# The second norm's root moved behind the gate and up products, in a decoder step on one Trainium2 core

## The diff under test

The norm's factor rstd is one number per token, a column here, so it commutes with the products. The new kernel builds the seven blocks from x * gain alone (ScalarE's `gained`, one tile per output slot) and applies rstd in two places: to the four quarters of each gate and up pair's gate product ahead of the Silu (`times_rstd`, from PSUM), and to the sum of the down projection's four quarters in place of the up side's factor (three VectorE operations per tile in the last quarter, a copy in place of the addition in the first). The first half of the blocks is begun during the last output slot; column sums, root and broadcast stand inside and behind unit 0. GpSimd no longer makes the lows of B11. T1 is now written over another quarter of X2, each x tile goes to DRAM on its own, and the x that is read back for the residual goes to a place of its own (xback) in the last quarter. The core of the diff, with buffer addresses and unchanged helpers cut:

```diff
@@ -332,7 +344,7 @@
         def moving_of(c, ks):
             lo, hi = X2[:, ks, :, :], X2[:, slice(ks.start + HALF_K, ks.stop + HALF_K), :, :]
-            return {B11: lo[:, :, 0, :], T2: lo[:, :, 0, :], T1: lo[:, :, 0, :], T3: lo[:, :, 1, :],
+            return {B11: lo[:, :, 0, :], T2: lo[:, :, 0, :], T1: lo[:, :, 1, :], T3: lo[:, :, 1, :],
                     B21: hi[:, :, 0, :], T4: hi[:, :, 0, :], B22: hi[:, :, 1, :]}[c]
...
+            def keep_x(o):
+                sp.wait_ge(psum_read, G_OUT + o + 1)
+                sp.dma_start(x_keep[:, o * NT:(o + 1) * NT], xsum[:, o % 2, :]).then_inc(x2_kept[o % 2], 16)
...
             sp.dma_start(fraw[0][:, :, :], f_columns(0, 0)).then_inc(ff_in, 16)
+            for o in range(2):
+                keep_x(o)
             for o in range(5, KT):
                 slot(S_OUT + o, (S_OUT + o) % 2, columns(wout_v, o * P))
-                if o % 4 == 1 and o > 5:
-                    keep_x(o // 4 - 2)
...
+                keep_x(o - 3)
+            for o in range(KT - 3, KT):
+                keep_x(o)
+            sp.wait_ge(mc_low, 4 * (LOWS.index(T1) + 1))
+            sp.wait_ge(mc_made, 16)
             sp.dma_start(fraw[1][:, :, :], f_columns(1, 0)).then_inc(raw_in[1], 16)
...
             for t in range(2, N_DOWN):
-                if t < 6:
-                    g = t - 2
-                    sp.dma_start(X3[:, 4 * g:4 * g + 4, :].rearrange("p k n -> p (k n)"),
+                down_weights(t)
+                g = t - (NQ - 1) * KT - 2
+                if 0 <= g < 4:
+                    sp.wait_ge(prod_done, MADE + (NQ - 1) * KT)
+                    sp.dma_start(xback[:, 4 * g:4 * g + 4, :].rearrange("p k n -> p (k n)"),
                                  x_keep[:, 4 * g * NT:(4 * g + 4) * NT]).then_inc(x_back[g], 16)
-                down_weights(t)
                 q, o = divmod(t - 2, KT)
                 if q < NQ - 1 and o < SPAN:
@@ -793,17 +811,10 @@
                 for j in range(2):
                     low(2 * i + (S_OUT + j), (S_OUT + j) % 2)
-            for g in range(4):
-                pool.wait_ge(mc_high, g + 1)
-                pool.wait_ge(xn_ready, KT + 2 * g + 2)
-                ks = slice(2 * g, 2 * g + 2)
-                nc.gpsimd.tensor_tensor(MC[B11][:, 1, ks, :], X2[:, ks, 0, :], MC[B11][:, 0, ks, :].bitcast(F32),
-                                        ALU.subtract).then_inc(mc_first, 1)
...
             mm(S_OUT, G_OUT, 1, gate=attention_in, banks=0)
             mm(S_OUT + 1, G_OUT + 1, 0, banks=1)
-            with pe.Fori(1, KT // 2) as i:
+            with pe.Fori(1, KT // 2 - 1) as i:
                 mm(2 * i + S_OUT, 2 * i + G_OUT, 1, banks=0)
                 mm(2 * i + (S_OUT + 1), 2 * i + (G_OUT + 1), 0, banks=1)
-            pe.wait_ge(psum_read, G_FF)
-            column_sums(1)
-            spread_rstd(1)
+            mm(S_FF - 2, G_FF - 2, 1, banks=0)
+            mm(S_FF - 1, G_FF - 1, 0, banks=1, half=half_done)
...
             def unit(pp, uu):
...
+                    if first and i in (0, 3):
+                        pe.wait_ge(psum_read, G_FF - 1 if i == 0 else G_FF)
+                    if first and i == 5:
+                        column_sums(1)
@@ -1247,10 +1263,7 @@
                     out = PS[:, BANK[i], 0:HALF]
                     for k in range(HALF_K):
                         if first and k % 2 == 0:
-                            if i == 0:
-                                pe.wait_ge(mc_first, k // 2 + 1)
-                            else:
-                                pe.wait_ge(mc_low, 4 * (i - 1) + k // 2 + 1)
+                            pe.wait_ge(mc_low, 4 * LOWS.index(i) + k // 2 + 1)
                         for w, h in ((0, 0), (0, 1), (1, 0)):
...
-            for uu in range(BODY):
+            unit(0, 0)
+            spread_rstd(1)
+            for uu in range(1, BODY):
                 unit(0, uu)
...
-                x = X2[:, f, :, :].rearrange("p a n -> p (a n)") if m == 1 else X3[:, f, :]
-                nc.scalar.activation(squares(m)[0][:, f % 2, :], x, ACT.Square).then_inc(sq_ready, 1)
+                x = xsum[:, f % 2, :] if m == 1 else X3[:, f, :]
+                nc.scalar.activation(squares(m, f)[0], x, ACT.Square).then_inc(sq_ready, 1)
...
+            def take_c11(pp, uu):
+                act.wait_ge(prod_done, pp * (BODY * PRODUCTS) + (PRODUCTS * uu + 3))
+                if is_number(pp, 0) and uu == 0:
+                    act.wait_ge(col_summed, 1)
+                else:
+                    act.wait_ge(h_kept, pp * 32 + 16 * (uu // 2))
+                nc.scalar.activation(sg[:, 0, 0, :], PS[:, BANK[2], 0:HALF], ACT.Copy).then_inc(c11_copied, 1)
             def gate(pp, uu, m, t):
-                if (m, t) == (0, 0):
-                    act.wait_ge(prod_done, pp * (BODY * PRODUCTS) + (PRODUCTS * uu + 3))
-                    if not (is_number(pp, 0) and uu == 0):
-                        act.wait_ge(h_kept, pp * 32 + 16 * (uu // 2))
-                    src = PS[:, BANK[2], 0:HALF]
-                else:
-                    ready, src = {(1, 1): (c22_ready, u3), (1, 0): (c21_ready, s1), (0, 1): (c12_ready, u2)}[m, t]
-                    act.wait_ge(ready, pp * BODY + (uu + 1))
-                    src = src[:, :]
-                nc.scalar.activation(sg[:, m, t, :], src, ACT.Silu).then_inc(sg_ready, 1)
+                n = {(0, 0): 1, (1, 1): 2, (1, 0): 3, (0, 1): 4}[m, t]
+                act.wait_ge(g_scaled, pp * 8 + (4 * (uu // 2) + n))
+                nc.scalar.activation(sg[:, m, t, :], sg[:, m, t, :], ACT.Silu).then_inc(sg_ready, 1)
+            def gained(f):
+                act.wait_ge(x_back[f // 4], 16)
+                nc.scalar.activation(X2[:, f, :, :].rearrange("p a n -> p (a n)"), xsum[:, f % 2, :], ACT.Copy,
+                                     scale=gains[:, 1, f:f + 1]).then_inc(xn_ready, 1)
...
-                act.wait_ge(psum_read, G_OUT + o + 1)
-                square(1, o)
-            root(1)
+                if o < KT - 1:
+                    act.wait_ge(psum_read, G_OUT + o + 1)
+                    gained(o)
+                    square(1, o)
...
-                if c == T4:
+                if c == B11:
+                    act.wait_ge(half_done, 1)
+                elif c in (B21, T3, T1):
+                    act.wait_ge(slot_done, S_FF)
+                elif c == T4:
                     act.wait_ge(prod_done, 3)
...
-            for c in (B11, B21, T3, T2):
-                for g in range(4):
-                    moving_high(c, g)
+            for g in range(4):
+                moving_high(B11, g)
+            for g in range(3):
+                moving_high(T2, g)
+            act.wait_ge(psum_read, G_FF)
+            gained(KT - 1)
+            square(1, KT - 1)
+            moving_high(T2, 3)
+            for g in range(4):
+                moving_high(B21, g)
             first_product(0, 0)
+            for g in range(4):
+                moving_high(T3, g)
             weight_high(0, 0, 4)
             for g in range(4):
                 moving_high(T1, g)
             weight_high(0, 0, 5)
             for g in range(4):
                 moving_high(T4, g)
-            gate(0, 0, 0, 0)
             for g in range(4):
                 moving_high(B22, g)
+            take_c11(0, 0)
             weight_high(0, 0, 6)
+            root(1)
@@ -1656,7 +1699,9 @@
                     if i == 4:
                         first_product(pp, uu)
                     if i == 6 and uu % 2 == 0:
-                        gate(pp, uu, 0, 0)
+                        take_c11(pp, uu)
+                    if i == 1 and uu % 2:
+                        gate(*was, 0, 0)
                     weight_high(pp, uu, i)
@@ -2128,6 +2173,20 @@
             def take_c12(pp, uu):
                 dve.wait_ge(c21_ready, pp * BODY + (uu + 1))
                 v.tensor_tensor(u2[:, :], made(pp, uu, 6), u2[:, :], ALU.add).then_inc(c12_ready, 1)
+            def times_rstd(pp, uu, m, t):
+                n = {(0, 0): 1, (1, 1): 2, (1, 0): 3, (0, 1): 4}[m, t]
+                if n == 1:
+                    dve.wait_ge(c11_copied, pp * 2 + (uu // 2 + 1))
+                    c = sg[:, 0, 0, :]
+                else:
+                    ready, c = ((c22_ready, u3), (c21_ready, s1), (c12_ready, u2))[n - 2]
+                    dve.wait_ge(ready, pp * BODY + (uu + 1))
+                    c = c[:, :]
+                    if not (is_number(pp, 0) and uu == 0):
+                        dve.wait_ge(h_kept, pp * 32 + 16 * (uu // 2))
+                v.tensor_tensor(sg[:, m, t, :], c, rstd[:, t * HALF:(t + 1) * HALF], ALU.mult).then_inc(g_scaled, 1)
...
-            for o in range(KT):
+            def residual(o):
                 if o % 4 == 0:
                     dve.wait_ge(x_back[o // 4], 16)
                 dve.wait_ge(slot_done, S_OUT + o + 1)
-                v.tensor_tensor(X2[:, o, :, :], X2[:, o, :, :], pair(G_OUT + o), ALU.add).then_inc(psum_read, 1)
```

(152 more changed lines are left out.)

63 lines of the change are left out of this document (22 added, 41 removed).

## The program it belongs to

```python
x = x + jnp.concatenate([y_pool, y_attn], axis=-1) @ w_out
h2 = rmsnorm(x, g_ffn)          # x * rsqrt(mean(x*x) + EPS) * g
x = x + (jax.nn.silu(h2 @ w_gate) * (h2 @ w_up)) @ w_down
y = rmsnorm(x, g_final)
```

## Where the time went without the edit

| what | value |
|---|---|
| median of three executions | 3045.44 us (3041.55 to 3045.44) |
| the profiled execution, own time | 3044.38 us |
| its span in the profile | 3042.7 us |
| PE (TensorE matmul) busy | 2931.6 us, 96% |
| DVE (VectorE) busy | 1725.2 us, 57% |
| ACT (ScalarE) busy | 920.6 us, 30% |
| POOL (GpSimd) busy | 369.7 us, 12% |
| matmuls of the 44 units (L1255) | 7392, 991.1 us busy, 23.1 us idle just before them |
| matmuls of the down projection (L1283) | 4224, 564.4 us busy, 3.8 us idle just before them |

### Its profile

How to read it: one execution, slowest core, us unless ns; L and a number is a source line. 1 busy time by engine, 2 the same in 40 slices (tenths; PEclk the granted TensorE clock), 3 DMA queues, 4 the chain that set the end, 5 groups by cost and what they waited for, 6 DMA issues and landing times.

```text
span 3042.7 us, 58044 instructions
## 1 busy us (share of the span) xinstructions
PE 2931.6 (96%) x23629; PEld 2772.8 (91%) x23629; DVE 1725.2 (57%) x2255; ACT 920.6 (30%) x1306; POOL 369.7 (12%) x153
## 2 busy tenths in 40 slices
PE   6999899999999998998899999999999999999998
PEld 5999379999977776998899999999999999999997
DVE  4556359789554444015877777777777643333234
ACT  4222212111144444112433333333333322212122
POOL 4333323333200001332000000000000000000000
PEclk9999999999999999998899999999999999999999
DMA  6322224333399998531232332323233263433332
GB/s 214 83 69 69 82 76 106 106 83 93 106 338 399 405 403 320 167 114 45 91 119 99 121 103 95 121 98 118 98 108 112 94 212 90 120 100 110 90 85 83
DMA packets 399866, 421.92 MB, mean 139 GB/s; under 512 B 12008, under 2 KB 351321, under 8 KB 397201
## 3 DMA queue, kind: packets, MB, share of 16 engines
q1 hardware_dynamic: 385221, 407.89, 40.9%
q10 hardware_dynamic: 12436, 7.62, 0.8%
q0 software_dynamic: 2048, 4.20, 0.5%
HBM read 384.83 MB, written 35.06 MB: 138 GB/s over the span
## 4 chain that ended last, share of the span: by engine, by line
PE 78%; DMA 4%; DVE 2%; SPq 1%; issue 1%; ACT 0%; DVEq 0%; ACTq 0%
PE PS L1255 32%; PE PS L818 20%; PE PS L1283 18%; DMA kpage<-in_cache_k 3%; PE PS L1078 3%; PE PS L1105 1%; PE PS L1139 1%; DVE MC L2196 0%; PE PS L1099 0%; PE PS L1163 0%; PE PS L1066 0%; PE PS L1119 0%; DVE X L2171 0%; PE PS L1045 0%; SPq L586 0%
## 5 line engine op out<-in xcount | busy, mean ns | idle before, releaser
L1255 PE MATMUL PS<-MC,hl 128*128 128x288 f32 x7392 | 991.1, 296 | 23.1 <-DVE MC L2196 10.1
L1255 PEld LDWEIGHTS PS<-MC,hl 128*128 128x128 f32 x7392 | 989.7, 190 | 24.5 <-issue 14.7
L1283 PE MATMUL PS<-GHL,w2hl 128*128 128x288 f32 x4224 | 564.4, 296 | 3.8 <-DVE GHL L2268 3.8
L1283 PEld LDWEIGHTS PS<-GHL,w2hl 128*128 128x128 f32 x4224 | 563.3, 189 | 4.8 <-DVE GHL L2268 4.8
L818 PE MATMUL PS<-HH,wh 128*128 128x288 f32 (+1 forms) x2112 | 462.7, 301 | 15.3 <-DVE HL L1777 4.5
L818 PE MATMUL PS<-HH,wl 128*128 128x288 f32 (+1 forms) x2112 | 454.0, 297 | 0.0
L818 PE MATMUL PS<-HL,wh 128*128 128x288 f32 (+1 forms) x2112 | 453.6, 297 | 0.0
L1583 ACT ACTIVATE hl<-fraw 128x1024 fp32r<-128x1024 f32 x264 | 280.0, 1061 | 483.6 <-PE PS L1255 350.9
L2097 DVE TENSOR_TENSOR hl<-fraw,hl 128x1024 fp32r<-128x1024 f32 x264 | 330.6, 1252 | 124.6 <-ACT hl L1583 120.6
L736 POOL TENSOR_TENSOR wl<-raw,wh 128x2048 fp32r<-128x2048 f32 x66 | 303.9, 4605 | 613.8 <-ACT wh L1309 600.0
L818 PEld LDWEIGHTS PS<-HH,wh 128*128 128x128 f32 (+1 forms) x2112 | 339.5, 188 | 26.6 <-issue 9.7
(11 more groups left out here) (199 smaller groups left out, 2286.0 us busy)
## 6 DMA issues: line engine op xcount, KB each, us to landing
kpage<-in_cache_k SPq DMA_DIRECT2D x128, 512.0 KB, 7.5
vpage<-in_cache_v SPq DMA_DIRECT2D x128, 512.0 KB, 7.2
raw<-in_w_in SPq DMA_DIRECT2D x50, 1024.0 KB, 5.7
fraw<-in_w_gate SPq DMA_DIRECT2D x22, 2048.0 KB, 8.1
fraw<-in_w_up SPq DMA_DIRECT2D x22, 2048.0 KB, 8.1
w2raw<-in_w_down SPq DMA_DIRECT2D x64, 704.0 KB, 4.8
raw<-in_w_out SPq DMA_DIRECT2D x16, 1024.0 KB, 6.0
h_keep<-sg SPq DMA_DIRECT2D x22, 576.0 KB, 2.8
```

The lines of the kernel that those rows point to most:

```text
L1255: last = nc.tensor.matmul(out, weights[:, w, k * P:(k + 1) * P], MC[i][:, h, k, :], start=(i in (0, 1, 3, 4) and k == 0 and w + h == 0), s ...
L1283: last = nc.tensor.matmul(pair(t)[:, n, :], w2hl[t % 2][:, w, f * P:(f + 1) * P], GHL[q % 2][:, h, f, n * HALF:(n + 1) * HALF], start=(f = ...
```

## On the chip

The changed kernel takes 3025.15 us (median of 7 executions), the kernel before 3044.23 us (median of 7). Predicted were 3027 us. One of the seven executions took 3008.55 us; single ones that lie 13 to 17 us under their median occur with the kernel before too (3032.35 and 3029.18 us in later series), no trace shows where they save it, and the medians do not rest on them. The profiled execution took 3025.72 us, with a span of 3023.9 us, against 3044.38 us and 3042.7 us before.

The account below looks back on a forecast made before the run. TensorE was taken to bound the kernel, starving behind VectorE where the change acts. From 3045.4 us, 20 saved before unit 1 and 1.6 added at the end gave 3027 us, range 3021 to 3034.

Parts of the forecast that it names:

- 20 us less in the stretch: Last output slot's end to unit 1's start: 62.9 us before, about 41 to 44 after, 19 to 22 us saved.
- TensorE starves there behind VectorE: Behind the last output slot: TensorE does only unit 0 in 62.9 us, and about 40 us are lost.
- the norm and the scalings: Between last output slot and unit 1: the change takes the norm and its 16 scalings off TensorE's path.
- The late weight load: Ahead of unit 1: one of the losses making up about 40 us; now starts after T4's sums, no longer ends last.
- up to about 31 us: VectorE behind the last slot: 27 block operations at 0.68 us, three weight lows at 1.2 us, and small sums.
- small sums: VectorE behind the last slot: unsized remainder beside block operations and weight lows, within up to about 31 us.
- The last product: Behind VectorE's work of up to about 31 us, ahead of unit 1: takes 3.2 us.
- the 4.5 us of weight sums, scalings and weight low: Ahead of unit 1: two weight sums, two scalings of 0.46 us and one weight low, another 4.5 us.
- The broadcast of rstd: After the last product, ahead of unit 1: takes 2.7 us, from the profile rows of the kernel before.
- product and broadcast would run at the lower level: Last product and broadcast before unit 1: a seam still broken by waits may lower the clock, a few us more.
- The strongest way to a slower result: In the units: new scalings between weight lows make TensorE wait 40 us, giving 3067 us; slower by over 0.2%: chance 0.04.
- Three chained operations for the last tile: Kernel's end: the last tile costs three chained operations where one of 0.75 us stood, about 1.6 us more.

## Review

### Why the prediction was right, and which terms were off

The kernel fell by 19 us, from 3044.2 to 3025.2, where 3027 had been forecast within 3021 to 3034. The main cause of the gain: between the last output slot and the second unit of the feed-forward part TensorE depends on VectorE's blocks, and the change took about 17 us of VectorE's operations out of that stretch (51.4 to 34.5 us busy) and ended VectorE's wait of 6.6 us for the second unit's raw weights, so that the second unit starts 39.8 us behind the slot and not 62.8.

**How near the number came, and why.** The mechanism held, but the number is nearer than its terms. The prediction summed 20 us less in the stretch and 1.6 more at the end, 18.4 less. The two profiled executions differ by 18.8 us: the stretch gave 23.0, and against it stand 1.5 us ahead of the slot's end, 0.8 in the units, 0.1 in the down projection and 1.7 behind it. The 1.5 us are scatter and not the change, as far as seven traces can show: the slot ended between 1417.8 and 1422.3 us in them, whichever version ran. That they and the slower start of the units fell against the larger gain is luck.

**VectorE bounds the stretch.** The prediction said that TensorE starves there behind VectorE. Right. With 16 scalings of the old size put back on VectorE as idle work, whose results nothing used, 11.8 us of it made the stretch 10.8 us longer and the kernel 9.6 us slower. With the block work of the last slot held until the slot's end the stretch was 6.5 us longer and the kernel 4.8 us slower. The scalings are the largest part of the gain, the early blocks the second.

**What the title of the change names is worth least.** The prediction set down "the norm and the scalings" together. They are not alike. With column sums, root and broadcast alone put back behind the slot the kernel took 3025.08 us, the same time, and the stretch grew by 1.9 us, of which the next 26 us gave 1.7 back, at a mean granted clock of 1.00 and not 0.88. The norm costs VectorE's order 7.5 us behind the slot and 5.5 us where it stands now, in front of the second unit: 2.98 of these are a wait for the broadcast of rstd ahead of a weight sum that does not use it. Whether that sum could be made during the wait was not tried. Deferring the norm pays because blocks can then be built without its result: that lets ScalarE do the gain within the slots and the first blocks begin there. With the norm where it was and only its factor applied later, the whole gain stayed.

**The late weight load.** The prediction had it as one of the losses, no longer last after the change. Right: with the second unit's raw weights loaded earlier and nothing else changed, the kernel before took 3037.8 us, 7.5 us less, and the stretch was 6.7 us shorter. In the changed kernel the load is issued at 1443.6 us, as T4's sums end, and the loads of that stretch land 8.0 to 9.7 us behind their issue, so by 1453.3 us, ahead of the first weight sum at 1457.9. What a late load would cost in the new order was not measured.

**The account.** From 62.8 us the early load takes 6.7, to 56.1 (each step read from one trace). The new order with scalings, norm and early blocks all put back stands at 59.8 us: 3.7 us are given back, 2.7 of them by the four lows of B11 (0.68 us each) that VectorE took from GpSimd, by their count and not by a run; about 1 us has no owner. Taking the three parts out again gives 20.0 us, to 39.8. With the three parts put back the kernel's time was that of the kernel before (ratio 0.9995, 0.9977 to 1.0014), although its stretch was still 3.0 us shorter; the longer end below makes up for 1.7 us of that, and the rest is within the interval.

**The sum's terms.** VectorE was to be done with unit 0 "up to about 31 us" behind the slot: measured 30.7 (1453.05 - 1422.34). That it came so near is luck in its parts. The prediction named 27 block operations at 0.68 us and three weight lows at 1.2, which is 22 us, and left 9 us to "small sums". In the trace 33 block operations start behind the slot's end, about 4 us more, and all else (small operations, residual and squares' sum, 1.8 us idle) comes to about 5 us, 4 less. The pace itself was right: 8 lows in a row took 5.43 us, 0.67 us apart. By the Trainium skill (Vector Engine (DVE) Microarchitecture Reference, Measured stream behaviour on trn2), ops in a row cost 1.0417 ns per column and some 75 ns each, measured there on integer streams; an estimate by it for 576 columns is 675 ns, and this trace agrees for float32. The last product was to take 3.2 us and took 3.5 behind its weight low (1453.05 to 1456.57); the 4.5 us of weight sums, scalings and weight low ahead of the second unit took 4.2 (1457.86 to 1462.09). The broadcast of rstd was the term most off in size: 2.7 us had been taken from the row of the kernel before, where it ran in a broken stretch; here it took 1.41 us, behind 8.2 us of unbroken matmuls. So the stretch shrank by 23.0 us where 19 to 22 were forecast.

**The clock.** The prediction feared that product and broadcast would run at the lower level. They did not: the granted clock over the stretch rose from 0.73 to 0.86 of full speed, as waits went away. During the broadcast it was 1.00 (2.4 GHz) and not 0.50 (1.2 GHz) as before, and the same ten small products took 1.41 us in place of 2.69. The column sums, behind a wait of 4.3 us, still had 0.50 and took 2.17 us. With the waits gone TensorE stands still for 17.6 us less in the stretch, and its products take 5.5 us less.

**The scalings in the units.** The strongest way to a slower result was that the 88 new scalings of 0.45 us, between the weight lows, show up as waits of TensorE, with 3067 us. They do not: TensorE is busy for all of a 240 us stretch in both kernels, with 1811 matmuls, and VectorE's busy time in it goes from 174.1 to 185.1 us. From the second unit's start to the down projection 961.5 us pass (2423.67 - 1462.14), 960.7 before; the 0.8 us more come in the first 26 us, in which the mean granted clock was 0.88 and not 0.92.

**The tail.** Three chained operations for the last tile were to cost 1.6 us. In the trace VectorE needs 0.75, 0.75 and 0.76 us there, and TensorE waits 3.96 us for the last squares' sum where it had waited 2.38: 1.6 us, as forecast. Not forecast was that TensorE's column sums behind the longer wait take 2.17 us at a granted clock of 0.50, in place of 1.26 at 1.00; the part from the broadcast to the end then took 24.5 us against 25.3. From the down projection's last product to the end it is 31.9 us against 30.1, 1.7 us more before rounding.

The Trainium skill (Perfetto Trace Analysis, Optimization Strategy) says to look for the gaps of the engine one optimizes for within the regime of interest, and to determine what is blocking it there. This stretch bears that out: over the whole kernel VectorE was busy for only 57% of the time, and in the 62.8 us that counted for 51.4.

### What to carry to other kernels

When a norm's factor commutes with the product behind it, look at what its absence allows (work that can begin before the statistic is known), not at the statistic's own latency: here moving the chain of sums, root and broadcast was worth 1.9 us of stretch and nothing in the kernel's time, while dropping the scalings was worth 10.8 us and beginning the blocks early 6.5. Price a move out of a stage boundary by counting the operations of the engine that feeds the matmuls there, each at its pace in a row, and see that the next stage has idle time for what is added: the 88 scalings of 0.45 us cost nothing amid the units, while 1.6 us at the kernel's end were paid in full. A load that waits for "all done" where its buffer is free earlier is a gain of its own (6.7 us of stretch and 7.5 us of time here), to be had without the rest. And where two versions are compared up to the start of a stage, look at the granted clock behind that point too: behind a wait of 4.3 us it was 0.88 over the next 26 us and behind one of 0.7 us 1.00, which is 13 matmuls or 1.7 us.

### What the runs showed of the hardware that was not expected

A long gap on TensorE is no measure of what filling it is worth. With the norm's column sums, root and broadcast put back behind the last slot, TensorE stood 4.6 us and 1.2 us around the column sums and did not begin unit 0 until 10.7 us behind the slot, at no cost to the time, as VectorE's string was the longer one.

Small products on TensorE take nearly twice as long at the lower level of its clock. The ten of the broadcast took 2.69 us at a granted clock of 0.50 (behind waits) and 1.41 us at 1.00 (behind 8.2 us of matmuls), the ten of the column sums 2.17 us at 0.50 and 1.26 us at 1.00. A row taken over from another place in the kernel has to come from one at the same level. The length of the wait alone does not tell which it is: at the kernel's end, behind a wait of 3.96 us, the column sums had 0.50 and took 2.17 us in the changed kernel, and 0.88 and 1.35 us in the version with scalings, norm and early blocks all put back.
